# Regrouping the dense tiles of an S5 stage, and reading a batch's last tile after the next scan

**Profiler page.** One profiled execution on the slowest core, in us unless ns is written; L12 is line 12 of the kernel. 1 busy time (PEld: TensorE's weight loads), 2 busy tenths in 40 slices (PEclk: granted clock), 3 DMA queues, 4 the chain that ended last, 5 costly groups with the idle time before them and its releaser, 6 DMA issues.

```text
span 1657.1 us, 24669 instructions
## 1 busy us (share of the span) xinstructions
PE 1614.5 (97%) x10008; PEld 1287.4 (78%) x10008; DVE 988.8 (60%) x1485; ACT 725.6 (44%) x1128; POOL 474.3 (29%) x169
## 2 busy tenths in 40 slices
PE   9999999999999997999999999998999999999998
PEld 7778688887788886878887886775778888888887
DVE  4356635786999999983563555978874222222133
ACT  4482433334566567755343333336763322222122
POOL 2221124342000000000434441234773344334332
PEclk9999999999999999999999999999999999999999
DMA  5232012335655554546643342222003323332332
GB/s 178 77 102 77 27 52 88 90 102 146 152 144 136 135 151 114 123 139 212 226 135 118 96 102 80 81 63 83 2 8 95 102 78 101 102 86 79 95 88 86
DMA packets 271382, 172.01 MB, mean 104 GB/s; under 512 B 91931, under 2 KB 249974, under 8 KB 271142
## 3 DMA queue, kind: packets, MB, share of 16 engines
q1 hardware_dynamic: 259664, 150.49, 32.6%
q10 hardware_dynamic: 11158, 18.08, 3.2%
q0 software_dynamic: 448, 1.88, 0.3%
HBM read 144.87 MB, written 16.78 MB: 98 GB/s over the span
## 4 chain that ended last, share of the span: by engine, by line
PE 87%; DVE 7%; ACT 2%; issue 1%; SPq 1%; DMA 1%; ACTq 0%; POOL 0%; DVEq 0%; POOLq 0%
PE PS L745 25%; PE PS L746 24%; PE PS L747 24%; PE PS L1357 1%; PE PA L974 1%; PE PS L1345 1%; PE PA L998 1%; PE PA L1097 1%; PE PA L1307 1%; PE PA L1099 1%; DVE ring_lo L2158 1%; PE PA L1002 1%; PE PA L1085 1%; PE PS L1061 1%; SPq L2973 1%
## 5 line engine op out<-in xcount | busy, mean ns | idle before, releaser
L2896 POOL TENSOR_TENSOR ring_lo<-ring,ring_hi 128x2048 fp32r<-128x2048 f32 (+2 forms) x90 | 395.2, 4391 | 1093.1 <-ACT ring_hi L1507 1090.5
L1507 ACT ACTIVATE ring_hi<-ring 128x2048 fp32r<-128x2048 f32 (+2 forms) x121 | 221.1, 1828 | 217.6 <-PE PS L747 167.6
L746 PE MATMUL PS<-U3l,ring_hi 128*128 128x512 f32 x352 | 139.9, 397 | 0.0
L745 PE MATMUL PS<-U3h,ring_hi 128*128 128x512 f32 x352 | 139.4, 396 | 0.0
L747 PE MATMUL PS<-U3h,ring_lo 128*128 128x512 f32 x352 | 138.9, 395 | 0.0
L2839 DVE TENSOR_TENSOR SF<-PS,rs 128x512 f32<-128x512 f32 x22 | 15.2, 692 | 162.7 <-PE PS L747 162.7
L745 PE MATMUL PS<-HT5h,ring_hi 128*128 128x512 f32 x256 | 106.1, 415 | 0.0
L747 PE MATMUL PS<-HT5h,ring_lo 128*128 128x512 f32 x256 | 101.9, 398 | 0.0
L746 PE MATMUL PS<-HT5l,ring_hi 128*128 128x512 f32 x256 | 101.9, 398 | 0.0
L2059 ACT ACTIVATE SF<-SF 128x512 f32<-128x512 f32 x22 | 13.9, 632 | 171.0 <-DVE SF L2839 171.0
L2158 DVE TENSOR_TENSOR ring_lo<-ring,ring_hi 128x2048 fp32r<-128x2048 f32 x31 | 70.5, 2287 | 21.6 <-ACT ring_hi L1507 21.4
(11 more groups left out here) (501 smaller groups left out, 4065.9 us busy)
## 6 DMA issues: line engine op xcount, KB each, us to landing
ring<-in_gla_w_in SPq DMA_DIRECT2D x20, 1024.0 KB, 5.2
ring<-in_s_w_in SPq DMA_DIRECT2D x16, 1024.0 KB, 5.9
ring<-in_s_w_glu SPq DMA_DIRECT2D x16, 1024.0 KB, 5.7
ring<-in_w_gate SPq DMA_DIRECT2D x22, 512.0 KB, 4.0
ring<-in_w_up SPq DMA_DIRECT2D x22, 512.0 KB, 5.2
ring<-in_w_down SPq DMA_DIRECT2D x16, 704.0 KB, 4.6
ring<-in_w_in SPq DMA_DIRECT2D x9, 1024.0 KB, 5.8
ring<-in_gla_w_out SPq DMA_DIRECT2D x8, 1024.0 KB, 5.6
```

What stands on the lines that cost most here:

```text
L745: pe.matmul(dst, w[0], x[0], start=start, stop=False)
L746: pe.matmul(dst, w[0], x[1], start=False, stop=False)
L1507: act.activation(ring_hi[:, n % NSLOT, 0:plan.size[n]], ring[:, n % NSLOT, 0:plan.size[n]], ACT.Copy)\
L2896: pool.tensor_tensor(ring_lo[:, n % NSLOT, at], ring[:, n % NSLOT, at], ring_hi[:, n % NSLOT, at].bitcast(F32), ALU.subtract).then_inc(wlo ...
```

**Timings so far.**

| | before |
|---|---|
| median of 3 runs | 1656.17 us |
| profiled execution, its own time | 1658.87 us |
| its span in the trace | 1657.1 us |
| TensorE busy | 1614.5 us, 97% |
| VectorE busy | 988.8 us, 60% |
| ScalarE busy | 725.6 us, 44% |
| GpSimd busy | 474.3 us, 29% |

**Task.**

```python
proj = h @ w_in                        # 512 x 1024 by 1024 x 4096
u, z = jnp.split(proj, [D_INNER], axis=-1)
bu = B_bar u                           # per group of 16 channels, complex, 64 states
_, states = lax.associative_scan(combine, (a, bu), axis=1)
y = real(C states) + d_skip * u32
y = jax.nn.gelu(y)
y = y * jax.nn.sigmoid(y @ w_glu + b_glu)
y = y * jax.nn.silu(z)
return y @ w_out
```

**Patch.** The dense tiles of u, z and `glu_a` keep their order, but are dealt to the batches by threes and twos where the first eight batches had three each and the others two. The last z tile falls in batch 10, not 9 (`Z_DONE`), and what hung on that batch moves with it. VectorE reads a batch's last u or z tile after the next batch's scan, its first tile after the low parts of the weights, and a middle one at the end of the batch. ScalarE sends out a batch's last tile after the next batch's weight split.

```diff
@@ -43,8 +43,10 @@
 GA = 8
 DENSE = [tile for j in range(6) for tile in (("s5_u", 4 + 2 * j), ("s5_u", 5 + 2 * j), ("s5_z", 2 * j), ("s5_z", 2 * j + 1))]
 DENSE += [("s5_z", m) for m in range(12, 16)]
-BESIDE = [DENSE[3 * b:3 * b + 3] for b in range(GA)] + [DENSE[24:26], DENSE[26:]]
-BESIDE += [[("glu_a", 2 * j), ("glu_a", 2 * j + 1)] for j in range(6)]
+Z_DONE = 10
+DENSE += [("glu_a", m) for m in range(12)]
+SIZES = (3, 2, 3, 2, 3, 2, 3, 2, 3, 3, 2, 2, 3, 2, 3, 2)
+BESIDE = [DENSE[sum(SIZES[:b]):sum(SIZES[:b + 1])] for b in range(NBATCH)]
 S5_LAST = [("glu_a", m) for m in range(12, 16)]
 
 
@@ -1135,10 +1137,10 @@
                     b_to_rows(b + 1, 1)
                 if b + 2 < NBATCH:
                     c_to_columns(b + 2)
-                if b == GA + 2:
+                if b == Z_DONE + 1:
                     by_feature(b - 1)
 
-                k = KD if b in (GA + 1, NBATCH - 1) else 6
+                k = KD if b in (Z_DONE, NBATCH - 1) else 6
                 dense(*beside[1], 0, k)
                 outputs(b)
                 if b + 1 < NBATCH:
@@ -1148,7 +1150,7 @@
                 else:
                     dense(*S5_LAST[0], 0, 4)
                 dense(*beside[1], k, KD)
-                if b != GA + 1:
+                if b != Z_DONE:
                     by_feature(b)
                 if len(beside) > 2:
                     dense(*beside[2], 0, KD)
@@ -1798,12 +1800,14 @@
             u_tile(3)
             for b in range(NBATCH):
                 if b > 0:
-                    for stage, m in BESIDE[b - 1][1:]:
+                    for stage, m in BESIDE[b - 1][1:-1]:
                         tile_out(stage, m)
-                if b + 1 < NBATCH and b != GA + 1 + 1:
+                if b + 1 < NBATCH and b != Z_DONE + 1:
                     b_rows(b + 1, 0)
                 split_weights(s5_used[b] + 2)
-                if b == GA + 1:
+                if b > 0:
+                    tile_out(*BESIDE[b - 1][-1])
+                if b == Z_DONE:
                     for i in range(4, GA):
                         gelu(i)
                 tile_out(*BESIDE[b][0])
@@ -1813,18 +1817,18 @@
                     columns(b + 2)
                 if b > 0:
                     by_rows(b - 1)
-                if b == GA + 1:
+                if b == Z_DONE:
 
                     act.wait_ge(gelu_done, GA)
                     act.wait_ge(tile_done, tiles["s5_z"][-1].t + 1)
                     for i in range(GA):
                         high("g", i, U[:, i, :], fresh(i)[0])
-                if b + 1 < NBATCH and b != GA + 1:
+                if b + 1 < NBATCH and b != Z_DONE:
                     rotations_of(b + 1)
                 outputs_of(b)
                 if b + 1 < NBATCH:
                     spread(b + 1)
-                    if b == GA + 1:
+                    if b == Z_DONE:
                         b_rows(b + 2, 0)
                         rotations_of(b + 1)
                 if b + 2 < NBATCH:
@@ -2524,28 +2528,31 @@
 
             for b in range(NBATCH):
                 scan(b)
-                own_tiles = [tile for tile in BESIDE[b] if tile[0] != "glu_a"]
-                for tile in own_tiles[:1]:
-                    scaled(*tile)
+                if 1 <= b <= Z_DONE:
+                    scaled(*BESIDE[b - 1][-1])
                 if b + 1 < NBATCH:
                     turns(b + 1)
-                if b == GA + 1:
-
-                    scaled(*own_tiles.pop())
+                if b == Z_DONE:
+
+                    for tile in BESIDE[b]:
+                        scaled(*tile)
                     b_factors(b + 2, lambda: fresh_lows(range(4)))
                     fresh_lows(range(4, GA))
                 for n in LOWS[b]:
                     low_weights(n)
-                if b + 2 < NBATCH and b != GA + 1:
+                if b < Z_DONE:
+                    scaled(*BESIDE[b][0])
+                if b + 2 < NBATCH and b != Z_DONE:
                     b_factors(b + 2)
-                for tile in own_tiles[1:2]:
-                    scaled(*tile)
                 if b + 2 < NBATCH:
                     state_factors(b + 2, lambda: skips(b + 1))
                 elif b + 1 < NBATCH:
                     skips(b + 1)
-                for tile in own_tiles[2:]:
-                    scaled(*tile)
+                if b < Z_DONE:
+                    for tile in BESIDE[b][1:-1]:
+                        scaled(*tile)
+            for n in range(LOWS[-1].stop, S5_END):
+                low_weights(n)
             dve.wait_ge(y_ps, NBATCH)
             for i in range(GA, KI):
                 low("g", i, U[:, i, :], *fresh(i))
```

**Outcome.** Slower: a run takes 2.1% more time than it did.

| | before | after |
|---|---|---|
| median (4 runs each) | 1656.54 us | 1691.33 us |
| lowest to highest | 1655.67 to 1657.12 | 1688.12 to 1693.34 |
| ratio, 95% interval | 1 | 1.0207 [1.0193, 1.0221] |
| profiled execution, its own time | 1658.87 us | 1689.77 us |
| its span | 1657.1 us | 1687.7 us |

A forecast was written before the change was run, and what follows sets the result against it. TensorE was taken to bound three-tile batches (22.1 us), a loop through VectorE's late read two-tile ones (20.3 us). Idle of 15, 8 to 10 and 1 to 3 us was written as 27 against 13, 13 us slower: 1667 us, range 1655 to 1676.

The forecast's parts named there:

- the loop: Batches pairing two and three tiles: second tile waits for the late read, two-tile interval 16.5 to 20.3 us, 15 us idle.
- the split: Batch 10, where gelu's output is split, behind two three-tile batches: VectorE waits for the last z tile, loss 8 to 10 us.
- 13 before: TensorE's idle time in the kernel before, at the end where batches hold two tiles: some 13 us by windows read.
- the tile's term: In the round over the second tile: six eighths of a dense tile on TensorE, put at 4.2 us.
- The late idle time: TensorE's idle time after gelu's output is split: said to fall to 1 to 3 us.
- The strongest other way: Round hides in VectorE's order, TensorE idles only where gelu's output is split: 5 us won, 1651 us; faster overall 0.14.

**Why the prediction was right in direction and wrong in size.**

The forecast was 13 us of loss by its sum, 1667 us (1655 to 1676); measured were 1691.33 us, 34.8 us of loss. The sum was not clean: its terms (15 us for the loop, 8 to 10 at the split, 1 to 3 later) make 24 to 28 us, it wrote 27 against 13 before and called that 13, and 1667 us is only 11 us above the time before.

**Main cause.** The change makes two rounds through several engines that each take about 22 us a batch on average (22.2 and 22.4 us with one of them in place), where a batch takes about 20.2 us with neither (161.3 us for eight batches, VectorE busy 156.0 us of it). One goes over the last tile: VectorE reads it behind the scan, so TensorE opens the second tile late, the outputs stand behind six eighths of it, and the next scan waits for what follows. The other goes over the first tile: VectorE reads it behind the low parts of the weights, so ScalarE, which sends that tile before it copies rows, rotates and spreads, stands still, and TensorE's additions and VectorE's skips wait for it. With both reads put back the changed kernel takes 1666.63 us instead of 1691.33 us: 24.7 of the 34.8 us. Either read put back alone leaves 1692.15 us (the last) or 1687.82 us (the first). Most of the rest is the new dealing of the tiles, which by itself costs 8.6 us.

**Right: the loop over the second tile.** The prediction said that TensorE's interval with two dense tiles, from one batch's additions to the next's, would be stretched from 16.5 us, since two tile buffers and a late read hold the second tile. The trace shows four such waits of 3.6 to 4.8 us, 16.7 us, where about 15 were forecast, and with only this late read in place the kernel took 21.2 us more than with neither. The interval with three tiles stayed at 22.1 us in these pairs of batches, as said.

**Wrong: the price of that loop.** The forecast added the loop up to "19.7 us, about 20.3 with hand-overs", with six eighths of a tile at 4.2 us, and charged 3.8 us for each of four pairs, 15 us. The four intervals measured 21.87, 22.81, 21.87 and 24.70 us, 25 us more than undisturbed ones. The step that failed is the tile's term: after each wait TensorE's products started 0.43 us apart at first, and the six eighths took 5.83 to 6.99 us, at a granted clock of 0.59 to 0.72 for the stretch. That is 7.9 us in four intervals, about all of the 8.0 us that TensorE was busy longer over the program for the same products; the sum had only idle time, at full clock. The reading of the middle tile, 0.6 us ahead of the next scan, was left out as well. This is not the second round's doing: with the first read put back, so that only the foreseen loop stays, the four intervals still average 22.6 us and the kernel takes 1687.82 us.

**Wrong: one loop was named, there were two.** The sum followed VectorE's late last read and not its late first read into ScalarE's queue. With the last read put back alone nothing was won (1692.15 us), because additions then waited 19.2 us for ScalarE; with ScalarE sending the first tile after the spreading, and that read still late on VectorE, the kernel took 1670.28 us. Where the first round already holds the batches back, the second adds little to the time: 3.5 us (1691.33 against 1687.82 us). The changed kernel shows it in one wait of additions, 3.6 us in batch 0, which the forecast lacked.

**Nearly right: the split and the end.** A loss of 8 to 10 us was forecast at batch 10, where gelu's output is split; the trace has 2.0, 7.0 and 1.8 us of waits there, 10.8 us. The late idle time was put at 1 to 3 us; two `glu_a` tiles wait 4.4 us for ScalarE, which reads out the last tile of a batch behind the next weight split. With the old dealing, where six batches hold two `glu_a` tiles, five tiles waited 11.1 us for this. With both reads back that order of sending remains, at 1666.63 us against 1665.02 us with the dealing alone; the two intervals overlap, so its price in the changed kernel is not resolved in these runs.

**Right: the dealing wins nothing.** The strongest other way, a gain of 5 us if the loop were hidden, did not come about even with both reads in their old places: the dealing alone took 1665.02 us, 8.6 us more than before. The likely reason is that the 20 us a batch that VectorE sets lie above the mean of TensorE's two and three tiles, 19.3 us. In that trace TensorE waits 5.9 us ahead of the outputs of four batches, which start when VectorE has finished the scan's state, and 8.0 us for the low parts of the first `glu_a` weights, which now come behind the split (before, the longest wait at the split was 7.0 us).

The idle terms add up: 16.7 us at second tiles, 10.8 at the split, 4.4 at the end, 3.6 in batch 0, 2.0 elsewhere make 37.5 us against 14.9 before. The 22.6 us more and the 8.0 us of slower products are the 30.6 us between the spans. Against the forecast, the loop cost 25 us and not 15, which is the largest part of the miss; each other term is off by less than 4 us.

**What to carry to other kernels.**

Before moving a read of a buffer later on the engine that does it, follow every engine whose queue holds something behind that read, also an engine that only sends the result out: what stands behind it in that queue is delayed too. When an engine that was never idle is made to wait some 4 us per round, as here, price the slower products after the wait as well, and put them into the length of the round if they stand in it. A cause can be masked: when undoing one suspect wins nothing, undo the others with and without it before the suspect is cleared.

**What the runs showed of the hardware.**

After each of the four waits of 3.6 to 4.8 us TensorE's clock was down: the next 18 products took 5.83 to 6.99 us, at a granted clock of 0.59 to 0.72, instead of 4.2 us (three quarters of a 5.55 us tile) at 1.00. The 8.0 us that TensorE was busy longer in the changed kernel are a quarter of the whole loss by the spans, and because the slower products stand in the loop, they also lengthened the loop that made the waits. With both reads back TensorE's busy time is 1617.4 us, 2.9 us above before.

With the last read put back alone ScalarE stood idle for 7.80 us while the rows that it copies next were ready: the sending of a tile that stood ahead of them waited for VectorE. Moving that sending behind the spreading brought the kernel from 1692.15 to 1670.28 us.
